# Chunk-wise first stage, longer q/k pipeline, softmax sums partly on VectorE, residual loads on GpSimd's queue and earlier down-projection weights, in one kernel

## The chip, the cores and the metric

The kernel runs on the eight cores of one Trainium2 chip. Each core works on one sample of the batch with its own copy of the weights; the cores exchange nothing. The metric is the device time of the slowest core in microseconds (us).

A core has TensorE (PE in the views: matmuls; PEld is its weight load), VectorE (DVE), ScalarE (ACT), GpSimd (POOL) and SyncE (SP). Transfers are issued from an engine's queue: in this kernel from SP (`DMA("sp", ...)`) and GpSimd (`DMA("pq", ...)`), after the change also from ScalarE (`"aq"`). A queue issues in program order: an issue that waits holds back those behind it.

## The reference, cut to what matters

```python
for i in range(DEPTH):                                   # 2 layers
    mod_l = (silu_c @ w_mod[i] + b_mod[i])               # six vectors of 2048
    h_l = modulate(x, g_pre_mix[i], mod_l[:, 0], mod_l[:, 1])
    q_l, k_l, v_l, f_l = split_proj(h_l @ w_in[i])       # 8 q heads, 2 k, 2 v, 8 Fourier groups
    q_l = apply_rope(rms_norm(q_l, q_norm[i]), cos, sin)
    k_l = apply_rope(rms_norm(k_l, k_norm[i]), cos, sin)
    ...
    attn_l = latent_attention(q_l, k_l, v_l, k_c, v_c)   # softmax over 2048 + 256 keys
    four_l = fourier_mix(f_l, w_four[i])                 # 2-D DFT, then a map per group
    mix_l = merge_groups(attn_l, four_l, g_attn_out[i], g_four_out[i], w_out[i])
    x_new = x + mod_l[:, 2] * rms_norm(mix_l, g_post_mix[i])
    ...                                                  # the 256 context tokens likewise, in layer 0
    h_l = modulate(x, g_pre_ffn[i], mod_l[:, 3], mod_l[:, 4])
    y_l = conv_glu(h_l, w_up[i], conv_w[i], conv_b[i], w_down[i])   # 2048 -> 2 x 5632 -> 2048
    x = x + mod_l[:, 5] * rms_norm(y_l, g_post_ffn[i])
```

## The kernel before

Activations lie with the channels on the partitions: 2048 channels are 16 slices of 128. The 2304 tokens are five chunks: four of 512 (the latent tokens) and one of 256 (context). `hy[c]` holds the normed and modulated input of chunk c, 16 KB per partition; it is later overwritten by the concatenated group outputs and by the input of the channel mixing. A 128-channel output column of a projection over one chunk is 16 matmuls ("a unit" below).

The order on each engine is the order in which the program is written; a small scheduler adds semaphore waits where tiles share data or SBUF (all tiles have hand-given addresses, and many share them). `pipe.defer(n, fn)` puts `fn` off by n ticks; a tick is one unit. So work on a unit's result is written some units later.

Each layer runs six stages:

- **First stage** (`phase_A`). In layer 0 it begins with `prologue` (32 of 96 modulation items, each a weight tile of 512 KB and 16 matmuls of two columns, then `evac_A`) and `modulate0` (nine blocks of 256 tokens of x, one after the other: load, Square on ScalarE, sum by 16 matmuls with ones, `rstd` on ScalarE, multiply on VectorE, 16 writes of `hy` on ScalarE). Then the 18 columns of q, k and f (Fourier input), column by column over all five chunks, with four weight buffers `wqkf`; each weight's load is written at the column's first unit. A q or k unit goes through `qk_stage2` (sum of squares by a matmul, `rstd`, and `qn` on VectorE) one tick later and `qk_stage3` (pair swap by a matmul, rope on VectorE, for q a store to `QK` from two buffers `qo`) one tick after that. An f column ends with `f_fold` and `f_rest` and a store to `GCS`. Last come 18 V units (16 matmuls of 256 columns). In layer 0 the other 64 modulation items run between units (`modbg.step`). With the last column GpSimd's queue gets 16 copies `WOB`<-`wout` (HBM to HBM, f32 to bf16).
- **Fourier stage** (`phase_F`): loads `tabC`, `tabS` and the groups `gcs` on SP, matmuls, norms into `hy[c][:, 8:]`.
- **Attention** (`phase_T`): per query chunk four pairs of heads; per pair 18 key tiles: scores (`psb<-qT,kT`), Exp on ScalarE into `pT`, then `pT` with V and `pT` with ones (the softmax sum). At the end of a pair Ln and Exp of the sum, and two VectorE operations per head (`ao`, `sqa`); `finish` norms a chunk's eight heads.
- **Output projection** (`phase_O`): 16 columns per chunk with `wo` tiles on SP's queue; `tail`, one tick after a chunk, loads the residual `xr` in four quarters into two buffers, adds it on GpSimd, stores `R1`, and makes the next `hy`.
- **Up-projection** (`phase_U`): 44 columns of gate and value with `wup` tiles, convolution, GELU and product on ScalarE and VectorE, stores to `ACTL`. Modulation items of the next layer run between units.
- **Down-projection** (`phase_D`): per chunk 16 columns of 44 slices; a weight tile `wdn` holds a quarter column (11 slices, 352 KB), in ten buffers. Chunk 0's input `ab0` stays in SBUF, those of the other chunks are loaded (`ab`, four parts). `tail` adds the residual `xall` and, in layer 0, makes the next layer's input.

Lines 308, 311, 314, 317 and 320 of the views are the helpers for matmul, ScalarE, and VectorE's (and GpSimd's) three kinds of operations; line 323 issues transfers.

## Time and profile before

| | us |
|---|---|
| median of 3 runs | 7538.61 (7317.31 to 8098.9) |
| profiled execution, slowest core | 7324.78 |
| its span | 7323.2 |
| TensorE busy | 6313.8 (86%) |
| ScalarE busy | 2372.5 (32%) |
| VectorE busy | 2054.6 (28%) |
| GpSimd busy | 681.0 (9%) |
| on the chain that ended last: PE / DMA / DVE / ACT | 80% / 10% / 4% / 3% |

Stages in the profiled execution start at (us): prologue 0, first stage 316, Fourier 904, attention 1009, output projection 1470, up-projection 1850, down-projection 3277; layer 1: 4065, 4538, 4643, 5085, 5401, 6626. A wait counts only where TensorE has nothing else to do. Matmul ends are modelled, so the rate is read from a group's length over its count, not from the mean of one.

### The profile page before, as it was taken

What the parts mean: (1) busy time and instruction counts of PE and PEld (TensorE: products, weight loads), DVE (VectorE), ACT (ScalarE), POOL (GpSimd) and SP (SyncE); (2) the same over time, 40 slices, a digit from 0 to 9 for tenths busy, and PEclk for the clock granted to TensorE, in tenths of its full rate; (3) what the DMA queues carried; (4) which work ended last, traced back from release to release, by engine and by line L of the source; (5) the groups of instructions that cost most, each with busy time, mean ns of one, the idle gap of its engine ahead of it and who ended that gap; (6) DMA issues with size and microseconds to landing.
All of it is one profiled execution on the core that took longest, in us unless ns stands there. A gap on an engine that the chain in (4) does not pass through costs nothing.

```text
span 7323.2 us, 89318 instructions; the slowest of 8 cores (7264.1 to 7323.2 us)
## 1 busy us (share of the span) xinstructions
PE 6313.8 (86%) x33076; PEld 3035.0 (41%) x33076; DVE 2054.6 (28%) x2270; ACT 2372.5 (32%) x3702; POOL 681.0 (9%) x824
## 2 busy tenths in 40 slices
PE   1367689877999999989999696799789999998997
PEld 1234334333455555544445243333334444443443
DVE  0213231133333333330322333211243333330112
ACT  1512258745322222221223212586442222221111
POOL 1000000022100000000222100000230000000112
PEclk9688889998999999999999798899899999999999
DMA  8664610056556666326778444000564343335775
GB/s 154 133 111 88 120 43 12 15 185 207 117 109 112 117 114 112 75 50 206 260 243 251 132 73 111 30 18 30 192 171 79 64 79 71 72 72 166 226 228 170
DMA packets 325624, 882.34 MB, mean 120 GB/s; under 512 B 28496, under 2 KB 126672, under 8 KB 306896
## 3 DMA queue, kind: packets, MB, share of 16 engines
q0 software_dynamic: 71808, 358.12, 25.8%
q1 hardware_dynamic: 253392, 518.49, 22.6%
q8 instruction: 275, 4.51, 0.3%
q14 instruction: 149, 1.22, 0.1%
HBM read 1016.75 MB, written 200.02 MB: 166 GB/s over the span
## 4 chain that ended last, share of the span: by engine, by line
PE 80%; DMA 10%; DVE 4%; ACT 3%; issue 2%; SPq 1%; POOL 1%; ACTq 0%; DVEq 0%; POOLq 0%
PE psb L308 80%; DMA QK<-qo 2%; DMA wqkf<-wqkf 2%; DMA wo<-WOB 2%; DMA wm<-wmod 1%; DMA wdn<-WDB 1%; SPq L323 1%; ACT rs L311 1%; DVE ys L317 1%; DVE mixs L317 1%; POOL mixs L317 1%; DMA wmU<-wmod 1%; DVE xb L317 0%; ACT sq L311 0%; ACT rd L311 0%
## 5 line engine op out<-in xcount | busy, mean ns | idle before, releaser
L308 PE MATMUL psb<-ab,wdn 128*128 128x512 bf16 (+1 forms) x6336 | 1328.6, 369 | 82.6 <-DMA wdn<-WDB 82.4
L308 PEld LDWEIGHTS psb<-ab,wdn 128*128 128x128 bf16 x6336 | 621.9, 98 | 767.1 <-issue 99.8
L311 ACT ACTIVATE gbuf<-psb 128x512 f32<-128x512 f32 (+1 forms) x396 | 225.1, 569 | 1432.6 <-PE psb L308 1432.1
L311 ACT ACTIVATE pT<-psb 128x512 bf16<-128x512 f32 (+1 forms) x1168 | 625.6, 591 | 172.9 <-PE psb L308 172.8
L320 DVE CAST vbuf<-psb 128x512 bf16<-128x512 f32 (+1 forms) x396 | 260.7, 660 | 1409.1 <-PE psb L308 1409.1
L308 PE MATMUL psb<-hy__32_74,wup 128*128 128x512 bf16 x2816 | 627.0, 381 | 10.4 <-DMA wup<-wup 10.4
L308 PE MATMUL psb<-hy__35_77,wup 128*128 128x512 bf16 x2816 | 623.7, 380 | 0.0
L308 PE MATMUL psb<-hy__34_76,wup 128*128 128x512 bf16 x2816 | 622.4, 379 | 0.0
L308 PE MATMUL psb<-hy__33_75,wup 128*128 128x512 bf16 x2816 | 622.1, 379 | 0.0
L317 DVE TENSOR_TENSOR ys<-ys,rs 128x512 f32<-128x512 f32 (+1 forms) x144 | 230.5, 1671 | 1116.9 <-ACT rs L311 1116.9
L308 PE MATMUL psb<-pT,vt 128*128 128x512 bf16 (+1 forms) x1168 | 459.0, 393 | 74.7 <-ACT pT L311 68.3
L314 DVE SCALAR_TENSOR_TENSOR cbuf<-gbuf,cw,cbuf 128x2047 f32<-128x2047 f32 (+1 forms) x264 | 455.8, 1727 | 72.4 <-ACT cbuf L311 58.3
L308 PE MATMUL psb<-pT,ones 128*128 128x512 bf16 (+1 forms) x1168 | 458.7, 393 | 0.0
L308 PEld LDWEIGHTS psb<-hy__32_74,wup 128*128 128x128 bf16 x2816 | 276.5, 98 | 336.7 <-issue 16.9
L308 PEld LDWEIGHTS psb<-hy__35_77,wup 128*128 128x128 bf16 x2816 | 273.6, 98 | 325.5 <-issue 2.2
L308 PEld LDWEIGHTS psb<-hy__34_76,wup 128*128 128x128 bf16 x2816 | 273.3, 98 | 324.3
L308 PEld LDWEIGHTS psb<-hy__33_75,wup 128*128 128x128 bf16 x2816 | 272.6, 98 | 325.3
L311 ACT ACTIVATE sqd<-psb 128x512 bf16<-128x512 f32 (+1 forms) x144 | 82.1, 570 | 966.2 <-PE psb L308 966.2
L317 DVE TENSOR_TENSOR mixs<-mixs,rs 128x512 f32<-128x512 f32 (+1 forms) x288 | 243.5, 920 | 517.2 <-ACT rs L311 517.2
L308 PE MATMUL psb<-qT,kT 128*128 128x512 bf16 (+1 forms) x1168 | 354.2, 391 | 28.0 <-DMA qT<-QK 27.2
L317 POOL TENSOR_TENSOR mixs<-mixs,xr 128x512 f32<-128x512 f32 (+1 forms) x144 | 196.8, 1395 | 1893.4 <-DVE mixs L317 999.9
L317 POOL TENSOR_TENSOR xall<-ys,xall 128x512 f32<-128x512 f32 (+1 forms) x140 | 183.8, 1339 | 1163.2 <-DVE ys L317 1162.6
(149 smaller groups left out, 5990.6 us busy)
## 6 DMA issues: line engine op xcount, KB each, us to landing
wdn<-WDB SPq DMA_DIRECT2D x576, 352.0 KB, 4.1
wup<-wup POOLq DMA_DIRECT2D x88, 1024.0 KB, 8.7
wo<-WOB SPq DMA_DIRECT2D x144, 512.0 KB, 4.1
wm<-wmod POOLq DMA_DIRECT2D x96, 512.0 KB, 9.0
wmU<-wmod POOLq DMA_DIRECT2D x96, 512.0 KB, 6.3
WDB<-wdn POOLq DMA_DIRECT2D x32, 1408.0 KB, 16.0
ACTL<-ast SPq DMA_DIRECT2D x88, 384.0 KB, 3.2
ab<-ACTL SPq DMA_DIRECT2D x24, 1408.0 KB, 17.5
```

The costliest lines, as they stand in the source:

```text
L308: return S.op("pe", lambda e: e.matmul(out, lhsT, rhs, start=start, stop=stop), r, w)
L311: return S.op("act", lambda e: e.activation(out=out, in_=in_, func=func, **kw), r, w, relax=relax)
L314: return S.op("dve", lambda e: e.scalar_tensor_tensor(out=out, in0=in0, scalar=scalar, in1=in1, op0=op0, op1=op1), r, w, relax=relax)
L317: return S.op(eng, lambda e: e.tensor_tensor(out=out, in0=in0, in1=in1, op=op), r, w, relax=relax)
L320: return S.op("dve", lambda e: e.tensor_copy(out=out, in_=in_), r, w, relax=relax)
L323: return S.op(q, lambda e: e.dma_start(out=out, in_=in_), r, w)
```

## The change

In layer 0, `prologue` and `modulate0` are dissolved into `phase_A`: the same 32 items; blocks 0 and 1 of x are squared and scaled between them, and written to `hy[0]` after them (even slices on VectorE, odd on ScalarE). The first eight columns (both k, six q) then run chunk by chunk, with all eight weights in SBUF, and each chunk's four V units behind them; the next chunk's two x blocks are handled between these units. The second part runs the ten other columns (f with two q among them) column by column as before, from eight weight buffers. In layer 1 the first part is chunk by chunk too. `qn` gets six buffers, and `qk_stage3` is two (layer 0) or four ticks after `qk_stage2`; PSUM banks for units are four instead of three.

```diff
+        wb += [at(185728 + i * 4096, [128, 16, 128], BF16, "wqkf") for i in range(4)]
+        sqh = [at(92160 + i * 1024, [128, 512], BF16, "sqh") for i in range(2)]
+        qn = [at(a_, [128, 512], BF16, "qn") for a_ in (94208, 95232, 112640, 113664, 114688, 115712)]
+        qo = [at(116736 + i * 1024, [128, 512], BF16, "qo") for i in range(2)]
...
+        wv_t = at(174080, [128, 16, 256], BF16, "wv")
+        PA = (0, 1, 2, 7 if l else 6)
...
+                dst, dtok = qn[i % 6][:, :n], qn[i % 6].k()
...
+        P1 = [8, 9, 0, 1, 2, 3, 4, 5]
+        P2 = [10, 6, 11, 7, 12, 13, 14, 15, 16, 17]
+        order = P1 + P2
+        loaded = [0]
+
+        def load_w():
+            j = loaded[0]
+            loaded[0] += 1
+            DMA("pq", wb[j % 8][:, :, :], wqkf[l, order[j]], [], [wb[j % 8].k()])
...
-            w = wmap[cb]
-            pa = it % 3
+                return
+            w = wb[j % 8]
+            pa = PA[ucount[0] % 4]
+            ucount[0] += 1
...
+            def xapply(b):
+                if b >= 9:
+                    return
+                x_ = xb[b % 2]
+                t0, s = xbl[b]
...
+                for k in range(16):
+                    o_ = hy[c][:, k, u0:u0 + 256]
+                    if k % 2:
+                        apply_mod(0, 0, A1, s, o_, x_[:, k, :], k, [x_.k()], [hy[c].k(k)])
+                    else:
+                        j = k * 2 + s
+                        S.op("dve", lambda e, o_=o_, k=k, j=j: e.tensor_scalar(
+                            out=o_, in0=x_[:, k, :], scalar1=A1[0][:, j:j + 1], scalar2=m[:, j:j + 1],
+                            op0=ALU.mult, op1=ALU.add), [x_.k(), A1[0].k(), m.k("A")], [hy[c].k(k)], relax=True)
+                xload(b + 2)
...
+            DMA("sp", cc_t[:, :], cc[:, :], [], [cc_t.k()])
+            xload(0)
+            xload(1)
+            DMA("aq", bm_t[0][:, :], bmod2[0], [], [bm_t[0].k()])
+            DMA("aq", g2_t[0][0][:, :], g2[0, 0], [], [g2_t[0][0].k()])
+            ACT(silu_t[:, :], cc_t[:, :], AF.Silu, [cc_t.k()], [silu_t.k()])
...
+            modbg.plan(0, 0, 32, lambda: None)
+            modbg.step(10)
+            xsq(0)
+            xstat(0)
+            xsq(1)
+            modbg.step(4)
+            xstat(1)
+            modbg.step(12)
+            load_w()
+            modbg.step(2)
+            load_w()
+            modbg.step(2)
+            load_w()
+            modbg.flush()
+            modbg.evac_A(0)
+            xapply(0)
+            xapply(1)
+            DMA("aq", swp_t[:, :], swp_d[:, :], [], [swp_t.k()])
+            for l_ in range(DEPTH):
+                DMA("aq", qkn_t[l_][:, :], qkn[l_], [], [qkn_t[l_].k()])
+            load_rope("sp")
+            for _ in range(5):
+                load_w()
+            DMA("pq", wv_t[:, :, :], wv[0], [], [wv_t.k()])
...
+            for c in range(5):
+                b0, b1 = 2 * c + 2, 2 * c + 3
+                for j in range(8):
+                    unit(j, c)
+                    if j == 2:
+                        xsq(b0)
+                    elif j == 3:
+                        xstat(b0)
+                    elif j == 5:
+                        xsq(b1)
+                        xapply(b0)
+                    elif j == 6:
+                        xstat(b1)
+                if c < 4:
+                    vunits(c, lambda: xapply(b1))
+                else:
+                    vunits(c)
...
+        else:
+            for _ in range(8):
+                load_w()
+            for c in range(5):
+                for j in range(8):
+                    unit(j, c)
+                    if c == 0 and j == 0:
+                        load_rope("sp")
+                    if c == 1 and j == 7:
+                        DMA("pq", wv_t[:, :, :], wv[l], [], [wv_t.k()])
+                if c == 2:
+                    for c_ in range(3):
+                        vunits(c_)
+                elif c > 2:
+                    vunits(c)
+        DMA("pq", w4_t[:, :, :], w4[l], [], [w4_t.k()])
+        for _ in range(6):
+            load_w()
+        for j in range(8, 18):
+            if order[j] == 10:
+                pipe.defer(2, fold_tables)
+            for c in range(5):
+                unit(j, c)
+            if loaded[0] < 18:
+                load_w()
+                if loaded[0] == 18:
+                    for dc in range(16):
+                        DMA("pq", WOB[l, dc], wout[l, dc], [], [("WOB", l, dc)])
         pipe.flush()
```

Of layer 0's other 64 modulation items 48 move to attention and 16 to the up-projection (`evac_B` is split, `evac_C` new). In attention the heads run one after the other, two key tiles per step, the scores two steps ahead, with one Exp over two PSUM banks. Of a head's nine steps the first five are summed by VectorE in f32 (`acc`) and split into two bf16 parts (`ahi`, `alo`) which two matmuls with ones add; the last four are summed by matmuls as before. `qT`'s two buffers change places.

```diff
+        pT = [at(92160 + i * 2048, [128, 2, 512], BF16, "pT") for i in range(4)]
+        acc = [at(100352 + i * 4096, [128, 2, 512], F32, "acc") for i in range(2)]
+        ahi = [at(108544 + i * 1024, [128, 512], BF16, "ahi") for i in range(2)]
+        alo = [at(110592 + i * 1024, [128, 512], BF16, "alo") for i in range(2)]
+        ao = at(112640, [128, 8, 512], F32, "ao")
+        sqa = at(129024, [128, 8, 512], BF16, "sqa")
+        rd = [at(137216 + i * 2048, [128, 512], F32, "rd") for i in range(2)]
+        qT = [at(193920 - i * 8192, [128, 8, 512], BF16, "qT") for i in range(2)]
...
+        if not last:
+            modbg.setup([at(141312 + i * 4096, [128, 16, 128], BF16, "wmT") for i in range(4)])
+            modbg.plan(l, 32, 80, lambda: modbg.evac_B(l))
...
+            b = 2 * (idx % 2)
+            for u in range(2):
+                MM(ps[b + u][:, :n], kT[:, h // 4, (st_ + u) * 128:(st_ + u + 1) * 128], qT[qi % 2][:, h, :n], True, True,
+                   [kT.k(), qT[qi % 2].k()], [P(b + u)])
+            ACT(pT[idx % 4][:, :, :n], psall[:, b:b + 2, :n], AF.Exp, [P(b), P(b + 1)], [pT[idx % 4].k()], scale=scale)
...
+            for u in range(2):
+                MM(ps[po][:, :n], vt[:, st_ + u, (h // 4) * 128:(h // 4 + 1) * 128], p_[:, u, :n], j == 0 and u == 0,
+                   j == nj - 1 and u == 1, [vt.k(), p_.k()], [P(po)])
+            nd = ND if nj > ND else 0
+            if j >= nd:
+                for u in range(2):
+                    MM(ps[6][:, :n], ones_t[:, :], p_[:, u, :n], j == nd and u == 0, j == nj - 1 and u == 1,
+                       [ones_t.k(), p_.k()], [P(6)])
+            elif j == 1:
+                q_ = pT[(idx - 1) % 4]
+                TT(a_[:, :, :], q_[:, :, :], p_[:, :, :], ALU.add, [q_.k(), p_.k()], [a_.k()])
+            elif j > 1:
+                TT(a_[:, :, :], a_[:, :, :], p_[:, :, :], ALU.add, [a_.k(), p_.k()], [a_.k()])
+            if nd and j == nd - 1:
+                hi_, lo_ = ahi[hc % 2], alo[hc % 2]
+                TT(a_[:, 0, :], a_[:, 0, :], a_[:, 1, :], ALU.add, [a_.k()], [a_.k()])
+                CP(hi_[:, :], a_[:, 0, :], [a_.k()], [hi_.k()])
+                TT(lo_[:, :], a_[:, 0, :], hi_[:, :], ALU.subtract, [a_.k(), hi_.k()], [lo_.k()])
+            if nd and j == nj - 2:
+                for x_ in (ahi[hc % 2], alo[hc % 2]):
+                    MM(ps[6][:, :n], ones_t[:, :], x_[:, :n], False, False, [ones_t.k(), x_.k()], [P(6)])
...
+        for idx in range(N):
+            if idx + 2 < N:
+                s_step(idx + 2)
+            qi, h, j, nj, st_, hc = steps[idx]
+            if fin is not None and nj == 1:
+                finish(*fin)
+                fin = None
+            pv_step(idx)
...
+            if fin is not None and (idx == N - 1 or (h == 0 and j == 2)):
+                finish(*fin)
+                fin = None
+            if not last and j % 4 == 3:
+                modbg.step(1)
+        if not last:
+            modbg.flush()
```

In the output projection the `xr` loads move to GpSimd's queue, the first two at column 13, the others behind the adds that free their buffers; a following chunk's squares are summed one tick later.

```diff
                 for q in range(4):
                     x_ = xr[q % 2]
-                    DMA("sp", x_[:, :, :n], src[:, 4 * q:4 * q + 4, t0:t0 + n], [(sname, c, q)], [x_.k()])
                     for j in range(4):
                         dc = 4 * q + j
                         TT(mx[:, dc, :n], mx[:, dc, :n], rs_t[0][:, :n], ALU.mult, [mx.k(dc), rs_t[0].k()], [mx.k(dc)])
                         TT(mx[:, dc, :n], mx[:, dc, :n], x_[:, j, :n], ALU.add, [mx.k(dc), x_.k()], [mx.k(dc)], eng="pool")
+                    if q < 2:
+                        load_x(c, q + 2)
...
+            more = 1 if bi + 1 < nb else 0
...
-                pipe.defer(3 + q, lambda q=q: stats(q))
-            pipe.defer(7, second)
+                pipe.defer(3 + more + q, lambda q=q: stats(q))
+            pipe.defer(7 + more, second)
...
+        def load_x(c, q):
+            t0, n = CH[c]
+            DMA("pq", xr[q % 2][:, :, :n], src[:, 4 * q:4 * q + 4, t0:t0 + n], [(sname, c, q)], [xr[q % 2].k()])
...
+                if dc == 13:
+                    load_x(c, 0)
+                    load_x(c, 1)
```

The weights of the down-projection get a class of their own (ten buffers as before, in another order); the first five are loaded at the last column of the up-projection, whose two `wup` buffers change places. The first three columns of the first chunk run their quarters 0 to 2 ahead of the quarters 3.

```diff
+            self.t = [at(a, [128, 11, 128], BF16, "wdn")
+                      for a in (191168, 193984, 196800, 184320, 187136, *range(45056, 45056 + 5 * 2816, 2816))]
+            self.seq = [(dc, q) for dc in range(3) for q in range(3)] + [(dc, 3) for dc in range(3)]
+            self.seq += [(dc, q) for dc in range(3, 16) for q in range(4)]
+            self.seq += [(dc, q) for _ in range(nb - 1) for dc in range(16) for q in range(4)]
...
-            modbg.plan(l + 1, 0, 96, lambda: (modbg.evac_A(l + 1), modbg.evac_B(l + 1)))
+            modbg.plan(l, 80, 96, lambda: modbg.evac_C(l))
+            modbg.plan(l + 1, 0, 96, lambda: (modbg.evac_A(l + 1), modbg.evac_B(l + 1), modbg.evac_C(l + 1)))
...
+            if fc == NFC - 1:
+                if bg:
+                    modbg.flush()
+                dw = DownW(l)
+                for _ in range(5):
+                    dw.load()
...
-        for _ in range(NQ):
-            load_wq()
+        def quarter(pa, dc, q, n, a):
+            w = dw.use()
+            for f in range(11):
+                fc = 11 * q + f
+                MM(ps[pa][:, :n], w[:, f, :], a[:, fc, :n], fc == 0, fc == NFC - 1, [w.k(), a.k(q)], [P(pa)])
+            dw.load()
+
+        for _ in range(5):
+            dw.load()
         load_x(0)
...
+            if bi == 0:
+                for dc in range(3):
+                    for q in range(3):
+                        quarter(dc, dc, q, n, a)
...
                 pa = cnt % 4
-                for q in range(4):
-                    w = wq[(cnt * 4 + q) % NQ]
-                    for f in range(11):
-                        fc = 11 * q + f
-                        MM(ps[pa][:, :n], w[:, f, :], a[:, fc, :n], fc == 0, fc == NFC - 1, [w.k(), a.k(q)], [P(pa)])
-                    load_wq()
+                for q in ((3,) if bi == 0 and dc < 3 else range(4)):
+                    quarter(pa, dc, q, n, a)
```

The order of instructions at the places that matter. TensorE at the first units of layer 0, before: `hy__32` to `hy__36` are chunks 0 to 4, `wqkf_81` and up the weight buffers, `wm` the modulation weights.

```order
L308 MATMUL psb<-sq_112,ones_43 128x256 x16
L308 MATMUL psb<-silu_60,wm_106 128x2 x16
L308 MATMUL psb<-silu_60,wm_107 128x2 x16
L308 MATMUL psb<-hy__32_74,wqkf_81 128x512 x16
L308 MATMUL psb<-silu_60,wm_108 128x2 x16
L308 MATMUL psb<-hy__33_75,wqkf_81 128x512 x16
L308 MATMUL psb<-sqh_87,ones_43 128x512
```

The same place after the change, TensorE from the last modulation item on:

```order
L309 MATMUL psb<-silu_60,wm_122 128x2 x16
L309 MATMUL psb<-hy__32_74,wqkf_81 128x512 x16
L309 MATMUL psb<-hy__32_74,wqkf_82 128x512 x16
L309 MATMUL psb<-sqh_89,ones_43 128x512
L309 MATMUL psb<-hy__32_74,wqkf_83 128x512 x16
L309 MATMUL psb<-sqh_90,ones_43 128x512
L309 MATMUL psb<-hy__32_74,wqkf_84 128x512 x16
L309 MATMUL psb<-qn_91,swp_44 128x512
L309 MATMUL psb<-sqh_89,ones_43 128x512
L309 MATMUL psb<-sqx_115,ones_43 128x256 x16
```

One chunk now meets weight after weight, and the sums of the next x block (`sqx`) stand between units. TensorE at the end of layer 0's first stage, before: the V units (`wv`) stand ahead of the first Fourier table.

```order
L308 MATMUL psb<-wv_104,hy__35_77 128x256 x64
L308 MATMUL psb<-wv_104,hy__36_78 128x256 x32
L308 MATMUL psb<-tabC_118,gcs_120 128x512 x9
```

And after, where the last f column's last unit (weight buffer 1) and its folds stand there:

```order
L309 MATMUL psb<-hy__36_78,wqkf_82 128x256 x16
L309 MATMUL psb<-csw_104,fT_107 128x256
L309 MATMUL psb<-csn_105,fR_109 128x256
...
L309 MATMUL psb<-csw_104,fT_107 128x128
L309 MATMUL psb<-csw_104,fT_107 128x256 x2
L309 MATMUL psb<-tabC_128,gcs_130 128x512 x9
```

The V units have left this place. SP's queue where layer 0's down-projection begins, before (`ast` is the product of a column, on its way to `ACTL`):

```order
L323 DMA ACTC<-ast_162 128x256
L323 DMA wdn_171<-WDB 128x1408
L323 DMA wdn_172<-WDB 128x1408
...
L323 DMA wdn_180<-WDB 128x1408
L323 DMA xall_196<-R 128x16x512
L323 DMA ab_170<-ACTL 128x5632 x4
L323 DMA wdn_171<-WDB 128x1408
```

And after:

```order
L324 DMA ACTC<-ast_181 128x256
L324 DMA wdn_190<-WDB 128x1408
...
L324 DMA wdn_194<-WDB 128x1408
L324 DMA ACTL<-ast_182 384x1x512
L324 DMA ACTC<-ast_182 128x256
L324 DMA wdn_195<-WDB 128x1408
...
L324 DMA wdn_199<-WDB 128x1408
L324 DMA xall_216<-R 128x16x512
L324 DMA ab_200<-ACTL 128x5632 x4
L324 DMA wdn_190<-WDB 128x1408
```

Five of the ten first tiles moved ahead of the last column's stores; the eleventh stands behind `xall` and `ab` as it did.

## Rows read from the trace of the kernel before

**Rows 1.** Busy time by stage: length, busy us (count) of each engine, clock, DMA share.

```profile
0.00:316.09 316.09, 53.06 (x881) 42.10 (x882) 40.30 (x12) 114.20 (x174) 27.36 (x55) 0.79 0.76 153
316.09:903.70 587.61, 403.16 (x2775) 220.71 (x2775) 158.91 (x244) 114.86 (x211) 42.10 (x81) 0.84 0.58 105
1008.64:1470.34 461.70, 415.56 (x1816) 179.12 (x1817) 70.70 (x112) 362.19 (x682) 0.00 (x0) 0.94 0.04 13
1470.34:1849.95 379.61, 292.03 (x1424) 142.21 (x1424) 131.77 (x136) 185.65 (x303) 103.37 (x82) 0.88 0.64 202
4064.71:4538.37 473.66, 351.78 (x1711) 173.19 (x1712) 171.02 (x256) 116.55 (x215) 41.30 (x71) 0.87 0.42 90
```

**Rows 2.** Waits of TensorE, each in its stage: total us, times, longest.

```profile
PE psb L308 <- DMA wqkf<-wqkf: 112.6, 9, 14.2
PE psb L308 <- DVE qn L314: 79.4, 16, 38.1
PE psb L308 <- DMA wo<-WOB: 81.9, 6, 21.3
PE psb L308 <- DMA wo<-WOB: 45.9, 4, 16.0
PE psb L308 <- DMA qT<-QK: 19.0, 1, 19.0
```

**Rows 3.** Timeline of TensorE, prologue: start, length, operation, count, idle before.

```profile
130.67 0.56 PE L308 MATMUL psb<-silu,wm 128*128 128x2 bf16 x16 [3.55 <-DMA wm<-wmod]
316.09 6.02 PE L308 MATMUL psb<-hy__32_74,wqkf 128*128 128x512 bf16 x16 [14.24 <-DMA wqkf<-wqkf]
```

**Rows 4.** Groups by form: count, busy us, mean ns of one, idle before.

```profile
L317 DVE TENSOR_TENSOR xb<-xb,rs 128x4096 f32<-128x4096 f32 x9 | 39.8, 4425 | 135.0 <-ACT rs L311 135.0
L311 ACT ACTIVATE sq<-xb 128x4096 bf16<-128x4096 f32 x9 | 32.4, 3601 | 30.2 <-DMA xb<-xt 30.2
L311 ACT ACTIVATE hy__32_74<-xb,modt,A 128x256 bf16<-128x256 f32 x32 | 15.9, 586 | 9.2 <-DVE xb L317 9.2
```

**Rows 5.** Timeline of TensorE in layer 0 while the `WOB` copies run.

```profile
777.66 0.58 PE L308 MATMUL psb<-qn,swp 128*128 128x512 bf16 x1 [17.04 <-DVE qn L314]
```

**Rows 6.** TensorE's V units of one chunk; transfers: count, KB, median us to landing.

```profile
893.22 7.15 PE L308 MATMUL psb<-wv,hy__35_77 128*128 128x256 bf16 x64
...
tabC<-dftc SPq DMA_DIRECT2D x2, 2308.5 KB, 9.2
tabS<-dfts SPq DMA_DIRECT2D x2, 2048.0 KB, 14.3
```

**Rows 7.** Attention: chain of waits; ScalarE's timeline; groups by form.

```profile
1064.89 25.20 PE psb L308 x108
1092.16 25.20 PE psb L308 x108
1148.66 23.57 PE psb L308 x108
...
1150.11 1.09 ACT L311 ACTIVATE pT<-psb 128x512 bf16<-128x512 f32 x2 [0.23 <-PE psb L308]
1173.48 2.04 ACT L311 ACTIVATE pT<-psb 128x512 bf16<-128x512 f32 x4
...
L317 DVE TENSOR_TENSOR sqa<-ao 128x512 bf16<-128x512 f32 x64 | 44.3, 692 | 6.7
L317 DVE TENSOR_TENSOR ys<-ys,rs 128x512 f32<-128x512 f32 x128 | 214.6, 1747 | 1043.1 <-ACT rs L311 1043.1
```

**Rows 8.** Start of layer 0's down-projection: timelines of TensorE and of SP's queue.

```profile
3295.84 21.60 PE L308 MATMUL psb<-ab,wdn 128*128 128x512 bf16 x88 [18.93 <-DMA wdn<-WDB]
3336.75 7.38 PE L308 MATMUL psb<-ab,wdn 128*128 128x512 bf16 x22 [14.34 <-DMA wdn<-WDB]
...
3291.72 5.64 SPq L323 DMA_DIRECT2D wdn<-WDB  x10
3312.07 107.79 SPq L323 DMA_DIRECT2D wdn<-WDB  x43
```

340 lines of the change are left out of this document (151 added, 189 removed).

## Prediction

> **What bounds the kernel now.** I read the busy time by stage first [rows 1]. Outside the projections up and down TensorE has breaks: the prologue has TensorE busy for 53 of 316 us, layer 0's first stage for 403 of 588, attention for 416 of 462 at a granted clock of 0.94, the output projection for 292 of 380. So TensorE is the bound wherever nothing makes it wait, and what an edit is worth is the wait it takes from TensorE in its own stage. Then I read who ended those waits [rows 2]: in the first stages the q/k/f weights and VectorE's `qn`, in the output projection only `wo`. One 128x512 matmul in a dense stretch costs 23.57/108 = 0.218 us [rows 7], a 256-wide one about 0.11; all sums of TensorE work below use these two.
>
> **The change, part by part.** The sum is made against the profiled execution: span 7323.2 us, 1.6 us around it, 7324.8 in all. The median of the three runs shown, 7538.6, lies 2.9% above that.
>
> *First stage of layer 0.* Before, the first unit's matmul starts at 316.09 us, though the 32 modulation items it needs are done at 131.2 [rows 3]; between them lie nine blocks of x, one at a time, at 20.5 us (Square 3.60, multiply 4.43, sixteen 0.586 us writes [rows 4], and the matmuls and two small ScalarE steps between). After, two blocks are ready when the items are, and their writes are split over two engines: 8 x 0.586 = 4.7 us for each block. The items are bound by transfers (transfers busy 0.76 of that window [rows 1]); three q/k weights now come among them (about +9 us), the small constants leave (about -8). First matmul: 131 + 10 = 141 us. TensorE's work from there: 18 columns x 4 chunks x 16 = 1152 matmuls x 0.218 = 251, context 32, V 32, q/k statistics and swaps 20, folds 17, statistics of seven x blocks 12: 364 us. Stalls I add: three chunk ends where the second x block comes late (its chain after the statistics is 1 + 4.4 + 4.7 us plus the q/k work queued ahead, against 11 us of cover: 5 us, 7 with the lower clock after it) 21; first chunk, where weights, rope tables and two x blocks all load, 15; ScalarE's 3.6 us squares in front of q/k work 8. The 112.6 us of waits for weights [rows 2] go: a weight now serves eight units apart, seven others stand loaded. The WOB copies still meet q stores: before, one such stall was 17.04 us of TensorE, four of them 57 [rows 5]. After, the copies are queued behind the 18th weight, which waits for the unit group of column 6, so column 7's stores fall among them; five f units hide about half: 27 us. Stage end 141 + 364 + 71 = 576.
>
> *What V covered.* Before, 18 V units (4.5 x 7.15 = 32 us) stood between the last weights and the Fourier tables, and TensorE did not wait there [rows 6]. Now the last column does; `tabC` shares SBUF with the weight buffers 0 and 1, which the last two columns use, and on SP's queue it stands behind the last GCS store. So it starts some 6 us after the last unit, the tables need 9.2 and 14.3 us [rows 6], and in layer 0 one more table part and `gcs` follow: 25 us, in layer 1 22 us. Lower bound 0 if another cover appears, upper 32. The Fourier stage starts at 601 instead of 903.7: **-302** (bounds -250 to -345).
>
> *Layer 1's first stage* takes 473.7 us [rows 1] for 320 us of the same matmuls. Of its waits 79.4 are for `qn` [rows 2]: swaps asked for one unit after the norm. Two to four units later this wait goes, but not the piece that the WOB copies cause (38.1 of the 79.4 in one wait), taken as 35. Start 18 (the previous layer's tail on VectorE stays), first weight of the second part 4, clock and small waits 17: 394, so -80; with the table gap +22: **-58** (-20 to -115).
>
> *`qT` elsewhere in SBUF.* Its two waits, 27 us in all (8.2 and 19.0), go, but the Fourier norms on VectorE now stand before the first adds: **-17** (0 to -27).
>
> *Attention.* A pair of heads takes 27.27 us, 25.20 of it matmuls, 23.57 at full clock [rows 7]: 13.64 per head. Now TensorE has 18 + 18 + 10 = 46 matmuls instead of 54: 10.0 us. ScalarE's 1024-wide Exp isn't in the trace: four 512-wide ones take 2.04 in a row, two 1.09 [rows 7], so a wide one costs at most 1.09; below, 0.9 (one start saved). I take 1.0: 9 x 1.0 + 1.2 = 10.2 us. VectorE: four adds of 1024 at up to 2 x 0.692, three and two ops of 0.692: 9.0 us. No engine is free by much, and the half-steps alternate (Exp ends last in the first five steps, TensorE in the last four), so I take 11.1 per head in layer 1 and 11.4 in layer 0, which also gets 48 modulation items (0.56 us each [rows 3], half behind Exp). The range is 10.2 to 13.0. Behind the adds waits TensorE (the two halves of the sum at step 7) and ScalarE (a `pT` buffer, four of them). `finish` puts eight 0.75 us VectorE ops ahead of the next head's adds: some 8 us per chunk, 27 per layer. 32 x 2.54 - 28 = 53; 32 x 2.24 - 27 = 45: **-98** (-28 to -180).
>
> *Output projection.* On SP, `wo` loads stand behind `xr` loads that wait for GpSimd's adds; TensorE loses 81.9 and 45.9 us [rows 2]. On GpSimd's own queue the loads follow the adds that free them, and `wo` runs ahead. GpSimd has 103 of 380 us of work [rows 1], so the issues (below 1 us each) find room. TensorE's work is 282 and 250 us, so at most 98 and 66 can go: I take 88 and 60, **-148** (-128 to -164). By the Trainium skill, "DMA: Bandwidth & Descriptors", section "Issuing engines are not separate DMA queues", transfers run on the same 16 engines whichever engine issues them; were the wait one of bandwidth, the gain would be 0, a rival below.
>
> *Early down-projection weights.* TensorE idles 18.93 us before the first and 14.34 before the eleventh weight tile [rows 8]. Five tiles now load during the last up-projection column, so the first wait goes. But tile 11 is issued, as before, behind 4 MB of `xall` and four `ab` loads, and it landed 24.5 us after its issue at 3312.07. Tiles are used in the same number, so the stage can't pass that point sooner than tile 11 lands: only 1.76 of some 13 MB leave the queue ahead of it, with 45 us from the first issue at 3291.72 to it [rows 8], 45 x 1.76/13 = 6 us. **-12** in two layers (0 to -61). The Trainium skill, "DMA: Bandwidth & Descriptors", section "Queues, rings and completion order", says that each DMA engine takes one ring's descriptors in order. By that rule the early tiles move the stall and don't remove it; the trace's late eleventh tile agrees.
>
> *Up-projection, layer 0*: 16 modulation items moved in, 16 x 0.56 = **+9**.
>
> Sum: -302 - 58 - 17 - 98 - 148 - 12 + 9 = -626, so 7324.8 - 626 = 6699: **6700 us**, -8.5%.
>
> **The rivals.**
> *Attention gains nothing*: the adds, the wide Exp and the wait for the split sum hold a head at 13.6. For: three engines within 10% of each other. Against: each has 3 us of room in 13.6. Time 6700 + 98 = 6800.
> *The chunk-wise stage is bound by the vector engines*: per chunk VectorE has 37 us (8 x 2.8 of q/k, 2 x 4.4, 16 small writes) and ScalarE 34 against 41.5 of TensorE; with 20 us lost per chunk end instead of 7, and a further 50 to copies and tables, 6700 + 90 = 6790 to 6850.
> *The output projection's wait is bandwidth*: then 6700 + 148 = 6848. Against: its transfers are busy 0.64 of the time [rows 1].
> *Early weights do all they say*, that is the transfers behind don't matter: -61 instead of -12, 6650.
> *Slower*: VectorE's adds are slowed as `ys` is beside GpSimd, 1.747 against 0.692 us [rows 7]. A head would then take four adds of 3.5, three and two ops of 1.75: 22.7 us; 64 x (22.7 - 13.64) = +580, against -528 of the rest, and `finish` another 9 x 15: 7500. It is slower than before from 21.9 us per head. Against: GpSimd was idle in attention (0.00 [rows 1]) and gets only transfers to issue.
>
> **How the numbers follow.** Forecast 0.63; attention gains nothing 0.12; chunk-wise stage bound by vector engines 0.12; bandwidth 0.04; early weights 0.05; VectorE slowed 0.04, half of it past +2%. The forecast's own range, with the bounds above not all on one side, is 6590 to 6830. The range 6570 to 6900 takes in the first four rivals and, at its top, a median 2.9% above an undisturbed run, as the one shown. Faster by over 2% (about what can be told from no change) 0.95, within 0.03, slower 0.02.
>
> **What would show it.** First unit's matmul near 141 us; Fourier tables' matmul near 600 with a wait of some 20 us for `tabC` or `gcs` before it; no `wqkf` waits inside the first part; heads of 11 to 11.5 us with VectorE busy about 80%; no `wo` waits; in the down-projection no wait for the first tile and one of 20 to 30 us soon after. Wrong would be a first matmul after 170, heads over 13, or a down-projection that starts without any wait.

## The result, and the profile after

The changed kernel takes 6939.42 us in its profiled execution (span 6937.8), before took 7324.78 (7323.2). The ratio of the two kernels is 0.9485, with an interval of 0.9444 to 0.9525: 5.15% less. The forecast was 6700 (6570 to 6900), so the direction was right and the size too large by 239 us, 39 us beyond the range. (The medians, 6988.15 and 7429.24, hold executions in which one die ran at a lower clock; everything below is read without them, and where a profile had such a die, in the runs `e9_tables` and `e13_stat_later`, it is read on a core of the other die, 2 and 1.)

By stage, from the first matmul of each, both layers together where two are named. Before, attention and the down-projection began with waits of TensorE (8.2 and 19.0 us for `qT`, 18.9 and 14.9 for `wdn`), which the change removes; they are counted to these stages, as in the forecast. (So counted, layer 1's down-projection began at 6630 us before; the list of stages ahead has 6626.)

| us | before | after | change | forecast |
|---|---|---|---|---|
| layer 0: prologue, first stage and Fourier | 1000.5 | 791.7 | -208.8 | -302 |
| layer 1: first stage and Fourier | 559.8 | 497.6 | -62.2 | -58 |
| attention, with the waits for `qT` | 930.0 | 885.7 | -44.3 | -115 |
| output projection | 696.2 | 622.4 | -73.8 | -148 |
| up-projection | 2656.0 | 2668.3 | +12.3 | +9 |
| down-projection | 1480.8 | 1472.1 | -8.7 | -12 |
| sum | 7323.2 | 6937.8 | -385.4 | -626 |

Three stages hold the miss: layer 0's first stage, attention and the output projection. Of attention's 44 us 27 are the waits for `qT`, so attention itself gained 17 where 98 were forecast. Busy time by stage after the change, beside [rows 1] (length, busy us and count of TensorE, its weight load, VectorE, ScalarE, GpSimd, then the mean granted clock, transfers' share, GB/s): prologue, first stage, attention and output projection of layer 0, first stage of layer 1.

```profile
0.00:141.62 141.62, 24.40 (x545) 20.33 (x545) 12.48 (x15) 14.86 (x16) 22.08 (x45) 0.70 0.96 169
141.62:693.09 551.47, 390.24 (x2087) 210.32 (x2088) 204.65 (x310) 175.99 (x299) 13.55 (x27) 0.86 0.41 93
791.70:1241.81 450.11, 377.69 (x2329) 166.24 (x2329) 289.61 (x353) 332.57 (x386) 23.66 (x46) 0.98 0.38 67
1241.81:1588.20 346.39, 294.99 (x1425) 144.21 (x1424) 132.10 (x136) 186.82 (x304) 115.28 (x100) 0.95 0.69 222
3809.95:4219.59 409.64, 330.77 (x1711) 168.89 (x1712) 165.21 (x256) 116.70 (x216) 38.31 (x64) 0.92 0.45 101
```

The first stage has 390 us of TensorE's work in 551: 161 us are waits. The waits of TensorE, beside [rows 2] (total us, times, longest): layer 0's first stage, its output projection, layer 1's attention.

```profile
PE psb L309 <- DVE qo L315: 75.0, 3, 67.6
PE psb L309 <- DMA gcs<-GCS: 29.8, 1, 29.8
PE psb L309 <- ACT sqx L312: 21.4, 7, 10.2
PE psb L309 <- DVE t L318: 16.6, 6, 3.9
...
PE psb L309 <- ACT sqb L312: 39.9, 15, 4.8
PE psb L309 <- DMA wo<-WOB: 11.5, 2, 7.1
...
PE psb L309 <- ACT pT L312: 78.0, 67, 6.7
```

None of the large ones is among those of [rows 2]: `wqkf` is gone from layer 0's list and `wo` has nearly gone, but `qo`, `sqb` and `pT` stand there now. A single wait of 67.6 us is most of the first. Layer 0's transfers at that place, 433 to 516 us (count, KB, median us to landing; above them the two kinds of queues with packets, MB and share of the 16 engines' time):

```profile
q0 software_dynamic: 656, 8.91, 93.6%
q1 hardware_dynamic: 576, 0.52, 2.1%
...
WOB<-wout POOLq DMA_DIRECT2D x16, 512.0 KB, 45.6
...
QK<-qo SPq DMA_DIRECT2D x3, 128.0 KB, 48.8
```

A store of 128 KB takes 48.8 us to land while the 16 `WOB` copies hold the engines for 93.6% of the time. There are two `qo` buffers, so VectorE stops at the third store, and TensorE behind it (start, length, engine, operation, count, idle before):

```profile
485.56 0.69 DVE L318 TENSOR_TENSOR qo<-t,t 128x512 bf16<-128x512 f32 x1 [42.99 <-DMA QK<-qo]
...
516.65 3.57 PE L309 MATMUL psb<-hy__35_77,wqkf 128*128 128x512 bf16 x8 [67.65 <-DVE qo L315]
```

VectorE in one head of layer 1's attention (start, length, operation, count, idle before):

```profile
4452.95 0.69 DVE L318 TENSOR_TENSOR ao<-psb,rd 128x512 f32<-128x512 f32 x1 [3.44 <-ACT rd L312]
4453.75 0.69 DVE L318 TENSOR_TENSOR sqa<-ao 128x512 bf16<-128x512 f32 x1
4454.35 1.22 DVE L318 TENSOR_TENSOR acc<-pT,pT 128x1024 f32<-128x1024 bf16 x1
4455.74 1.22 DVE L318 TENSOR_TENSOR acc<-acc,pT 128x1024 f32<-128x1024 f32 x1 [0.17 <-DVE acc L318]
...
4461.20 0.69 DVE L318 TENSOR_TENSOR alo<-acc,ahi 128x512 bf16<-128x512 f32 x1
4465.33 0.69 DVE L318 TENSOR_TENSOR ao<-psb,rd 128x512 f32<-128x512 f32 x1 [3.44 <-ACT rd L312]
```

A head takes 4465.33 - 4452.95 = 12.38 us. VectorE works for 8.9 of them and then waits 3.44 for the reciprocal `rd` of the head's end, with the next head's adds queued behind `ao`. What stands between the last part of the split sum, `alo`, and `rd` are a matmul with ones, the scores and one Exp that ScalarE has queued ahead of it:

```profile
4462.04 0.38 PE L309 MATMUL psb<-alo,ones 128*128 128x512 bf16 x1
...
4462.99 1.02 ACT L312 ACTIVATE pT<-psb 128x1024 bf16<-128x1024 f32 x1 [0.89 <-PE psb L309]
4463.92 0.59 ACT L312 ACTIVATE rd<-psb 128x512 f32<-128x512 f32 x1
4464.60 0.63 ACT L312 ACTIVATE rd<-rd 128x512 f32<-128x512 f32 x1
```

### The profile page after: what moved, and what is told of

Same layout as the page of the kernel before. It is cut to its first block, busy times and chain, and to the rows that moved or that the text cites. A ratio compares the mean times of both kernels' runs of the same rounds, so it can differ in the third digit from the quotient of the medians.

```text
span 6937.8 us, 87030 instructions; the slowest of 8 cores (6902.2 to 6937.8 us)
## 1 busy us (share of the span) xinstructions
PE 6171.8 (89%) x32564; PEld 2962.1 (43%) x32564; DVE 2531.5 (36%) x2792; ACT 2275.2 (33%) x3046; POOL 699.8 (10%) x860
## 4 chain that ended last, share of the span: by engine, by line
PE 75%; DMA 8%; DVE 8%; ACT 4%; issue 2%; SPq 1%; POOL 1%; another core or an unknown queue 0%; ACTq 0%; DVEq 0%; POOLq 0%
PE psb L309 75%; DMA QK<-qo 2%; DVE mixs L318 2%; DVE acc L318 2%; ACT pT L312 2%; ACT rd L312 1%; DMA wm<-wmod 1%; DMA wdn<-WDB 1%; SPq L324 1%; DVE ys L318 1%; POOL mixs L318 1%; DVE ao L318 1%; DMA wmU<-wmod 1%; ACT rs L312 1%; DMA xb<-xt 1%
## 5 line engine op out<-in xcount | busy, mean ns | idle before, releaser
L309 PE MATMUL psb<-ab,wdn 128*128 128x512 bf16 (+1 forms) x6336 | 1325.7, 369 | 72.0 <-DMA wdn<-WDB 71.8
L312 ACT ACTIVATE pT<-psb 128x1024 bf16<-128x1024 f32 (+1 forms) x584 | 572.4, 1014 | 208.4 <-DVE acc L318 118.8
L309 PE MATMUL psb<-hy__32_74,wup 128*128 128x512 bf16 x2816 | 627.7, 381 | 11.5 <-DMA wup<-wup 11.5
L309 PE MATMUL psb<-hy__34_76,wup 128*128 128x512 bf16 x2816 | 622.4, 379 | 0.0
L318 DVE TENSOR_TENSOR mixs<-mixs,rs 128x512 f32<-128x512 f32 (+1 forms) x288 | 284.4, 1062 | 397.5 <-ACT rs L312 397.5
L309 PE MATMUL psb<-pT,vt 128*128 128x512 bf16 (+1 forms) x1168 | 351.4, 383 | 6.5 <-DVE ao L318 6.5
L312 ACT ACTIVATE cbuf<-gbuf,cbt,cw 128x2048 f32<-128x2048 f32 (+1 forms) x132 | 210.6, 1595 | 230.7 <-DVE cbuf L315 220.8
L312 ACT ACTIVATE cbuf<-cbuf 128x2304 f32<-128x2304 f32 (+1 forms) x88 | 177.4, 2016 | 318.7 <-DVE cbuf L315 318.7
```

The costliest lines, as they stand in the source:

```text
L309: return S.op("pe", lambda e: e.matmul(out, lhsT, rhs, start=start, stop=stop), r, w)
L312: return S.op("act", lambda e: e.activation(out=out, in_=in_, func=func, **kw), r, w, relax=relax)
L318: return S.op(eng, lambda e: e.tensor_tensor(out=out, in0=in0, in1=in1, op=op), r, w, relax=relax)
```

## The experiments

All but the last three start from the changed kernel. The diffs are cut: "..." stands for lines left out, and the remarks behind # are this text's. A time is the lowest of a kernel's executions, pairs are layer 0 / layer 1, and rows of waits are TensorE's (total us, times, longest) unless another engine is named.

**The copies.** `e1_wob_attn` issues them one per head in attention.

```diff
-                if loaded[0] == 18:
-                    for dc in range(16):
-                        DMA("pq", WOB[l, dc], wout[l, dc], [], [("WOB", l, dc)])
...
+            if j == 0 and hc < 16:                      # in phase_T's loop
+                DMA("pq", WOB[l, hc], wout[l, hc], [], [("WOB", l, hc)])
```

> The changed kernel, with one thing moved: the 16 WOB copies are issued one per head during attention instead of all at once in the first stage. Theory 1, that q stores queue behind the copies and hold VectorE, and through it TensorE: the waits of 67.65 us in layer 0 and 34.3 and 5.2 us in layer 1 go, the first stages take 470 to 485 instead of 551.5 and 365 to 372 instead of 409.6, attention stays within 10 us per layer because its transfers are busy for 0.04, and the time is 100 to 125 us under the changed kernel's. Rival: the stores wait for one another through the two qo buffers whatever else moves; then the first stage keeps most of the 67.65 and the time changes by less than 30. Second rival: issuing 16 copies from GpSimd beside VectorE's adds makes the adds slower; attention then grows by 20 to 50 us per layer and takes half of the gain back.

6867.3 us. First stage of layer 0 485.7 us, of layer 1 410.0: only one layer gained. In layer 1 the copies have nothing to wait for on GpSimd's queue (no modulation weights lie between), so they ran right behind the last `wqkf` load, where they had been. TensorE's largest wait in layer 1's first stage stayed:

```profile
PE psb L309 <- DVE fR L321: 34.2, 2, 33.0
```

That made layer 1 a control for layer 0. `e8_wob_anchored` lets each copy wait for a finished head:

```diff
...                                                     # taken out of the first stage as above
+            if j == 1 and 2 <= hc < 18:
+                DMA("pq", WOB[l, hc - 2], wout[l, hc - 2], [ao.k((hc - 2) % 8)], [("WOB", l, hc - 2)])
```

> The changed kernel, with the WOB copies one per head in attention in both layers, each waiting for a finished head, so that they can't run ahead. In the earlier run layer 1's copies had nothing to wait for in GpSimd's queue and ran in the first stage as before; its wait of 33 us stayed. Theory 1 (q stores queue behind the copies): layer 0's first stage takes 480 to 490 us as in that run, layer 1's 360 to 375 instead of 410, attention within 10 us per layer, the time 100 to 120 us under the changed kernel's. Rival, that layer 1's wait of 33 us is of another cause: its first stage stays at 405 to 410. Second rival, copies beside VectorE's adds slow attention: 20 us or more per layer.

6834.2 us. First stages 481.6 / 365.6, and attention 450.7 / 435.7, as without the copies (450.1 / 435.6). Busy time of layer 0's first stage and attention and of layer 1's first stage:

```profile
141.50:623.10 481.60, 385.62 (x2086) 208.88 (x2087) 204.69 (x310) 176.25 (x299) 5.81 (x11) 0.92 0.33 89
723.10:1173.80 450.70, 376.68 (x2330) 166.16 (x2330) 289.57 (x353) 332.57 (x386) 32.13 (x62) 0.98 0.48 86
3747.60:4113.20 365.60, 326.32 (x1712) 168.02 (x1713) 165.76 (x256) 117.18 (x216) 30.62 (x48) 0.96 0.33 90
```

And its transfers from 430 to 480 us, in layer 0's second part:

```profile
QK<-qo SPq DMA_DIRECT2D x6, 128.0 KB, 2.0
```

2.0 us instead of 48.8: the copies were the cause, worth 70 us in layer 0 and 44 in layer 1, and in attention they cost nothing.

**Attention.** `e2_nd0` takes VectorE's sums back; a chunk's norm then needs another bank than 6.

```diff
-        ND = 5
+        ND = 0
...
-                finish(*fin)
+                finish(*fin, bk=6 if idx == N - 1 else 4 + (hc + 1) % 2)
```

> The changed kernel, with the softmax sums all by matmuls again (no adds on VectorE; the sums of a chunk's eight heads go to another bank). TensorE then has 54 matmuls per head, 11.6 us, instead of 46, 10.0. Theory 1, that a head is held at 12.38 us by a loop (reciprocal, then ao and sqa, then the adds of the next head, which free the pT buffers that Exp waits for): heads of 12.0 to 12.6 us and attention within 12 us per layer of the changed kernel, so the adds bring nothing as they stand. Rival: TensorE still is the bound and every matmul counts; heads of 13.6 to 14.0, attention 40 to 50 us longer per layer.

6875.8 us; attention 427.7 / 394.0. Neither theory: it is shorter by 22 and 42 us. Layer 1's attention:

```profile
4288.40:4682.40 394.00, 388.38 (x1762) 169.98 (x1762) 72.19 (x112) 328.65 (x362) 0.49 (x1) 0.99 0.04 14
```

TensorE is busy for 388 of 394 us. So with heads one by one and the wide Exp attention is 34 and 47 us shorter than before (461.7 / 441.2, without the two `qT` waits), in layer 0 with 48 modulation items more, and the adds gave most of that back. A part of it is the granted clock, 0.99 here: before, a pair of heads took 27.27 us at 0.94 and 25.58 at 1.00 (lines under "Attention" in the next section). `e3_ao_late` keeps them and puts `ao` and `sqa` behind the next head's split sums, the chunk's norm one head later:

```diff
-            TT(ao[:, h, :n], ps[po][:, :n], r_[:, :n], ALU.mult, ...)
-            TT(sqa[:, h, :n], ao[:, h, :n], ao[:, h, :n], ALU.mult, ...)
...
+            lates.append(late)          # both, run at step 4 of the next head
...
-            if fin is not None and (idx == N - 1 or (h == 0 and j == 2)):
+            if fin is not None and (idx == N - 1 or (h == 1 and j == 1)):
```

> The changed kernel, with ao and sqa of a head put on VectorE behind the adds of the next head, and a chunk's norm one head later. Theory 1 (the loop through ao, sqa and the adds holds a head at 12.38 us): heads of 10.9 to 11.4 us, attention 30 to 45 us shorter per layer, the time 60 to 90 us under the changed kernel's. Rival: ScalarE's Exps and TensorE in turn, with two pairs of score banks, hold a head; it stays at 12.2 to 12.4 and the time within 15 us.

6879.0 us; attention 424.6 / 398.0. A head now:

```profile
4439.81 0.69 DVE L318 TENSOR_TENSOR sqa<-ao 128x512 bf16<-128x512 f32 x1
4442.02 1.23 DVE L318 TENSOR_TENSOR acc<-pT,pT 128x1024 f32<-128x1024 bf16 x1 [1.51 <-ACT pT L312]
...
4453.20 1.23 DVE L318 TENSOR_TENSOR acc<-pT,pT 128x1024 f32<-128x1024 bf16 x1 [1.51 <-ACT pT L312]
```

11.18 us, as the order theory says, and VectorE no longer waits for `rd`. The stage gained 25 and 38 us where 30 to 45 were expected: from the last `ao` of a chunk to the first of the next it takes 19 us (about 20 in the changed kernel), some 8 more than from head to head. `e7_late_spread` also spreads a chunk's eight norm operations, two per head, over heads 1 to 4.

```diff
-                STT(hy[c][:, h, :], ao[:, h, :n], ...)
...
+                norms.append(norm1)         # the same operation, put off
...
+                run_norms(2)                # at step 4, ahead of run_lates()
```

> The changed kernel, with ao and sqa behind the adds of the next head, as in the run before that did so, and the eight norm operations of a chunk spread two by two over the next chunk's heads 1 to 4. In that earlier run a head took 11.17 us, but a chunk's end cost 10 us more. Theory 1, that this is VectorE's 5.4 us of norm operations in front of the adds: chunk ends cost 3 to 4 us, attention 365 to 375 us in layer 1 and 390 to 405 in layer 0 (435.6 and 450.1 in the changed kernel), below the 394.0 and 427.7 of sums by matmuls. Rival, that the chunk's end is the sum over eight heads on TensorE and the wait for the new queries: attention stays at 395 and 423.

6829.2 us; attention 402.9 / 377.4, now shorter than with the sums by matmuls: over a chunk's end it takes 13 us instead of 19. `e12_pt6` asks whether it is the order or the buffers, with six `pT` buffers in the old order.

```diff
-        pT = [at(92160 + i * 2048, ...) for i in range(4)]
+        pT = [at(a, ...) for a in (92160, 94208, 96256, 98304, 176128, 178176)]
...                                                     # idx % 4 becomes idx % 6
```

> The changed kernel with six pT buffers instead of four, everything in its old order. Theory 1, that a head is held because an add that stands late behind ao and sqa keeps a pT buffer which ScalarE's Exp of four steps later wants: with six buffers the Exps run on, heads of 11.1 to 11.7 us instead of 12.38, attention 20 to 40 us shorter per layer, nearly as with ao and sqa put behind the adds. Rival, that the split sums (ahi, alo) come too late for the two matmuls of step 7: TensorE waits for alo instead, heads stay within 0.2 us of 12.38.

6938.9 us, attention 453.3 / 436.2: no gain. TensorE's waits in layer 1 moved from `pT` to the split sums:

```profile
PE psb L309 <- ACT pT L312: 37.3, 36, 5.4
PE psb L309 <- DVE ahi L321: 28.7, 31, 4.3
PE psb L309 <- DVE alo L318: 13.2, 31, 0.8
```

Two more buffers don't shorten a head; another order on VectorE does.

**Output projection.** `e5_xr_sp` puts the loads back on SP.

```diff
-            DMA("pq", xr[q % 2][:, :, :n], ...)
+            DMA("sp", xr[q % 2][:, :, :n], ...)
```

> The changed kernel, with the xr loads back on SP's queue (at the places where the change issues them). Theory 1, that moving them took away the wait for wo and a part of it came back as a wait for sqb: the wo waits return (60 to 100 us in layer 0, 30 to 50 in layer 1), the sqb waits shrink from 39.9 and 18.6 to under 10 each since GpSimd's adds have the time, and the output projection takes 370 to 385 us (now 346) and 300 to 318 (now 276). Rival, that the sqb waits come from the later sums and not from the missing wait: both waits add up, 390 us and more in layer 0.

6990.9 us; the stage takes 374.1 / 299.4. Layer 0:

```profile
PE psb L309 <- DMA wo<-WOB: 75.5, 6, 19.3
PE psb L309 <- ACT sqb L312: 6.7, 4, 4.4
```

So the move takes 64 us of `wo` waits from layer 0 and gives 33 of `sqb` waits back: 28 / 23 us net. The other 23 of the stage's 74 stay with the loads on SP too (the change issues them two columns before the chunk's end and sums the squares later); they were not taken apart. `e4_squares` writes the tail's squares every second column:

```diff
-                pipe.defer(2 + q, lambda q=q: squares(q))
-                pipe.defer(3 + more + q, lambda q=q: stats(q))
-            pipe.defer(7 + more, second)
+                pipe.defer(4 + 2 * q if more else 2 + q, lambda q=q: squares(q))
+                pipe.defer(5 + 2 * q if more else 3 + q, lambda q=q: stats(q))
+            pipe.defer(12 if more else 7, second)
```

> The changed kernel, with the squares of the output projection's tail written every second column instead of every column (from the fourth on), so that GpSimd's adds are done before ScalarE comes to them. Theory 1, that the wait for wo was replaced by TensorE waiting for ScalarE, whose column squares sqb stand behind tail squares that wait for GpSimd's adds: of the sqb waits of 39.9 and 18.6 us all but those of the last chunk (15 us in layer 0, none in layer 1) go, the stage is 25 to 35 us shorter in layer 0 and 15 to 25 in layer 1. Rival: GpSimd's 16 adds per chunk are the pace whatever the order, and the wait comes back at the norm or at the start of the up-projection; the sum of the stages changes by less than 10 us.

6879.1 us; the stage takes 310.8 / 247.7 (346.4 / 276.0), the up-projection behind it 11 us more in layer 0 and nothing in layer 1 (in the joined kernel below the 11 are not there). Layer 0's waits for `sqb`:

```profile
PE psb L309 <- ACT sqb L312: 5.3, 3, 3.3
```

The order was it: ScalarE's squares of the chunk before stood in front of the column's own and waited for GpSimd's adds.

**Down-projection.** `e6_down` moves `xall` behind column 4 of the first chunk and a chunk's four `ab` loads behind columns 5, 7, 9 and 11 of the chunk before.

```diff
-        load_x(0)
...
-                load_ab(bi + 1)
...
+                if bi == 0 and dc == 4:
+                    load_x(0)
+                if bi + 1 < nb and dc in (5, 7, 9, 11):
+                    load_ab(bi + 1, (dc - 5) // 2)
```

> The changed kernel, with the loads of xall and of the next chunks' ab spread over columns 4 to 11 of a chunk's down-projection instead of standing ahead of the eleventh weight tile. Theory 1, that the eleventh and following weight tiles land late because 9.6 MB of xall and ab go ahead of them: the wdn waits of 7.0 and 20.9 us in layer 0 and 3.0 and 20.8 in layer 1 go, the stages are 20 to 28 us shorter each, 40 to 55 us in all. Rival, that a weight tile alone cannot be brought in the 2.4 us that TensorE needs for it and the wait moves to later columns: under 15 us in all.

6890.5 us; the stages take 764.7 / 664.8 (785.2 / 686.8), 42 us less. In layer 1 this is left (23.8 in the changed kernel):

```profile
PE psb L309 <- DMA wdn<-WDB: 3.7, 1, 3.7
```

In layer 0 one long wait for `wdn` stays, 18.9 us near the stage's end; it was 18.4 before and 18.6 after the change. There the tile is issued behind three loads of 2 MB each, `xall` and two `hy` for the next layer. By the queue's order it may be the same kind of stall; no run moved these loads.

**Tables.** `e9_tables` puts V units back at the end of the first stage and loads `tabc` and `gcx` behind five `gcs`.

```diff
-                if c < 4:
+                if c < 3:
                     vunits(c, lambda: xapply(b1))
...
-                    for c_ in range(3):
-                        vunits(c_)
...
+        for c in ((0, 1, 2) if l else (3,)):         # behind the last column
+            vunits(c)
```

> The changed kernel, with V units put back at the end of the first stage (chunk 3 in layer 0, chunks 0 to 2 in layer 1) and the small tables and gcx of layer 0 loaded behind the first five gcs. Theory 1, that the V units had hidden the loads of tabC, tabS and gcs: the gcs waits of 29.8 and 18.1 us before the first table matmul fall to 8 to 14 in layer 0 (7 us of cover, and 10 us of loads moved back) and 0 to 4 in layer 1 (21 us of cover); first stage plus Fourier stage 13 to 22 us shorter in layer 0 and 13 to 18 in layer 1. Rival, that the loads start only when the last V units are done, or that taking the V units from between the chunks costs as much there: within 6 us per layer.

First and Fourier stage together take 644.0 / 480.9 us (650.1 / 497.6). Layer 1 gained 17, its `gcs` wait is 5.0. Layer 0's 6 us are within the spread of these stages over the runs that leave them alone (644.8 to 654.1), and its wait is still 24.7; what is late there was not followed.

**All joined.** `e10_joined` has `e4`, `e6`, `e7`, `e8` and `e9` in one.

> All repairs joined: copies one per head in attention, ao and sqa behind the adds with the norms spread, squares every second column, xall and ab spread, V units at the end of the first stage. If the causes lie in different stages and don't meet, the gains add: 107 (copies), 105 (attention), 53 (squares, net), 42 (down-projection) and 30 (tables) make 337, so 6600 us. Rival, that they share a resource (the copies now run beside slower or faster adds, the stages shift onto one another's transfers): 6640 to 6720.

6587.4 us, beside 7308.1 of before on that chip: about 0.901 (no interval is on record), and 352 us under the changed kernel. Alone the parts gained 105 (`e8`), 110 (`e7`), 60 (`e4`), 49 (`e6`) and, by its stages, 23 (`e9`), 347 in all: the gains add. Busy time of layer 0's attention and output projection, then of layer 1's first stage, attention and output projection:

```profile
714.40:1115.70 401.30, 363.13 (x2330) 166.25 (x2330) 289.61 (x353) 331.73 (x386) 32.09 (x62) 0.99 0.56 97
1115.70:1425.80 310.10, 286.75 (x1425) 140.91 (x1425) 123.63 (x136) 181.19 (x302) 115.07 (x100) 0.97 0.75 246
3622.20:3972.00 349.80, 326.27 (x1711) 168.07 (x1712) 165.59 (x256) 117.10 (x216) 30.62 (x48) 0.97 0.34 94
4060.00:4438.60 378.60, 342.18 (x1506) 139.46 (x1506) 283.85 (x336) 321.90 (x362) 8.31 (x17) 0.98 0.17 37
4438.60:4686.60 248.00, 245.48 (x1136) 110.82 (x1135) 100.82 (x104) 143.03 (x231) 87.63 (x76) 1.00 0.74 243
```

**How many steps on VectorE.** On the joined kernel, `e11_joined_nd3` sums three steps there and `e14_joined_nd6` six (`ND = 3` and `6`; `ao` follows the split sums).

> The joined kernel, with three steps of a head summed by VectorE instead of five; TensorE then has 50 matmuls per head (10.8 us) instead of 46 (9.9), VectorE 2.8 us less. Theory 1, that ScalarE and VectorE hold a head of 11.17 us rather than TensorE: attention within 6 us per layer of the joined kernel. Rival, that TensorE's work decides again: 20 us or more longer per layer; second rival, that VectorE's adds still decide: 10 us or more shorter per layer.

> The joined kernel, with six steps of a head summed by VectorE instead of five: 44 matmuls per head instead of 46, one more add of 1.4 us. Three steps made attention 19 us longer in layer 1 with the waits of TensorE unchanged at 36 us, which says that TensorE's work sets the head. Theory 1, that this goes on: attention 8 to 14 us shorter per layer than 401 and 379. Rival, that five steps is the point where VectorE and ScalarE take over (VectorE would have 10.3 us of a head's 11.2, and the split sums come one step later, at the matmuls that want them): attention equal within 4 us or up to 25 us longer per layer.

6638.8 and 6624.5 us (the second 0.9061 of before, 0.9035 to 0.9088); attention 424.8 / 397.5 and 417.6 / 397.5, against 401.3 / 378.6 with five. With three the waits for `pT` are the same and TensorE's 4 more matmuls per head, 4 x 0.216 x 32 = 28 us, show as 19 to 24: the rival that TensorE's work decides. With six its 2 fewer matmuls per head would save 14 us, but TensorE waits for the split sums, which it did not with five; in layer 1:

```profile
PE psb L309 <- DVE alo L318: 12.1, 29, 0.4
PE psb L309 <- DVE ahi L321: 6.7, 28, 0.7
```

These 19 us are not the whole of it, and the rest was not followed; of the three counts tried five is the best, as the second run's rival had it.

**The first part's order.** `e13_stat_later`, on the joined kernel, sums the x blocks one unit later behind the Squares.

```diff
-                    elif j == 3:
+                    elif j == 4:
                         xstat(b0)
...
-                    elif j == 6:
+                    elif j == 7:
                         xstat(b1)
```

> The joined kernel, with the sums of a chunk's two x blocks one unit later (behind the fifth and the eighth unit instead of the fourth and seventh). Theory 1, that TensorE's waits for sqx (1.8 us at each of seven sums, 10.5 in the first chunk) are there because a Square of 3.6 us, queued behind a unit's own squares, cannot be done within one unit of 3.6 us: all but the first chunk's go, the first part is 9 to 13 us shorter, the time 6575 to 6580. Rival, that the chunk's pace is VectorE's (33 us of work and the wait t in 51 us per chunk), which now gets its x block later: the wait moves to the next chunk's first unit, nothing gained or 5 to 10 us lost.

6595.9 us, no gain (6587.4); the first stage takes 469.5 us (471.6). The `sqx` waits have gone, and this stands first in the list:

```profile
PE psb L309 <- DVE t L318: 26.3, 9, 17.5
```

ScalarE's `sqh` stands there too, with 8.1. In the joined kernel `t` was 15.0, `sqh` 0.6 and `sqx` 21.7. The chunk's pace is not set by a sum put too early; the waits that took its place are for VectorE and ScalarE.

## Why the prediction missed, step by step

- *First matmul at 141 us, items bound by transfers*: right, 141.62.
- *TensorE's 364 us in layer 0's first stage*: right at full clock (the stage's matmul columns at 0.218 us per 512 make 362), but TensorE was busy for 390.2 at a granted clock of 0.86. From its first matmul to the tables' the forecast had 460 us and it took 551.5: these 26 us more, for which the sum had 2 at each of three chunk ends, and waits of 161 where it had 27 + 44 + 25 = 96.
- *The WOB copies, 27 us*: the term that was most mis-sized in that stage. The step took four waits of the kernel before, 57 us, and let five f units hide half. But the stall is no sum of store waits: once a third store was due, it lasted as long as the copies did. These began at 433, the last landed at 515.8 and TensorE went on at 516.65; five f units ahead of column 7 hid 16 of those 83 us. It cost 67.6, or 70 by `e8_wob_anchored`. In layer 1 the 35 that were taken for it measured 44.
- *Other stalls of layer 0's first stage, 44 us*: with the copies away some 65 are left in the first stage's list of waits. Counted from 0, chunks 1 and 2 take 51.3 us each for 42 of work and chunk 3 takes 45.2 for 40, so 9, 9 and 5 are lost where 7 each were taken; the first chunk takes 71.8 and loses 30 where 15 were taken. That is the rival of the vector engines in its place, at a fraction of its price. The table gap was sized about right: 29.8 for 25, and 18.1 for 22.
- *Layer 1's first stage and Fourier, -58*: right, -62.
- *`qT`, -17*: -27. Both waits went and nothing came back for them.
- *Attention, -98*: -17, the largest miss of all. The failed step is "no engine is free by much ... so I take 11.1". It added each engine's work and not the loop through them: `rd`, `ao`, `sqa`, four adds of 1.39, the split, the matmul that adds it, the last Exp, `rd` again make 12.38. A head took 12.38 in layer 1 instead of 11.1, and 12.78 in layer 0, where modulation items stand between, instead of 11.4: 32 x 1.28 + 32 x 1.38 = 85 us. That the order makes the loop is shown by `e3_ao_late`: with `ao` and `sqa` behind the adds a head takes 11.18. The durations were right (adds 1.22 and 0.17 of gap for at most 1.38, Exp 1.02 for 1.0), and so was the base for most pairs: in layer 1 too most take 27.27, and only four, three of them right behind a chunk's end, 25.6 (the first `ao` of three pairs, before; the granted clock is 1.00 from the first line to the second and 0.94 from there to the third):

```profile
4781.93 0.69 DVE L317 TENSOR_TENSOR ao<-psb,rd 128x512 f32<-128x512 f32 x1 [11.71 <-ACT rd L311]
...
4807.51 0.69 DVE L317 TENSOR_TENSOR ao<-psb,rd 128x512 f32<-128x512 f32 x1 [22.69 <-ACT rd L311]
...
4834.78 0.69 DVE L317 TENSOR_TENSOR ao<-psb,rd 128x512 f32<-128x512 f32 x1 [24.39 <-ACT rd L311]
```

  The rival "attention gains nothing", at 0.12, is close to what came, through the cause it named, though a head took 12.4 to 12.8 and not 13.6.
- *Output projection, -148*: the mechanism was right, the `wo` waits fell from 81.9 and 45.9 to 11.5 and 2.4. What failed is that the time would be TensorE's. The old wait had covered ScalarE's squares, which wait for GpSimd; uncovered they cost 39.9 and 18.6. Layer 0 kept 11.5 of waits for `wo`, and TensorE was busy for 295.0 us where 282 were taken, at a granted clock of 0.95; 39.9 + 11.5 + 13 is its whole miss of 64.
- *Early down-projection weights, -12*: right, -8.7, through the eleventh tile: in layer 0 it is used 54.0 us after the stage's start instead of 59.8, behind a wait of 20.9 where 20 to 30 was forecast.

```profile
3024.71 12.03 PE L309 MATMUL psb<-ab,wdn 128*128 128x512 bf16 x55
3043.72 14.10 PE L309 MATMUL psb<-ab,wdn 128*128 128x512 bf16 x55 [6.98 <-DMA wdn<-WDB]
3078.75 4.16 PE L309 MATMUL psb<-ab,wdn 128*128 128x512 bf16 x11 [20.93 <-DMA wdn<-WDB]
```

  The Trainium skill, "DMA: Bandwidth & Descriptors", section "Queues, rings and completion order", says that each DMA engine takes one ring's descriptors in order. The late tile agrees, and `e6_down` shows it: with the loads ahead of it moved, the wait of 20.9 is gone.
- *The other rivals*: VectorE's wide adds were not slowed (1225 ns each against the 3.5 us of the slower case), the `wo` wait was not bandwidth (`e5_xr_sp` brings it back with the same loads on SP's queue), and the early weights did not do all they say.
- *Up-projection, +9*: 9.5 in layer 0 as counted, and 2.8 in layer 1.

## What to carry to other kernels

Price a stage by its loop, not by its busiest engine: follow one buffer or one scalar from engine to engine until it comes back, and add every operation that stands in order between. A wait that is removed uncovers what it hid; ask which engine was late behind it, and by how much, before the whole wait is booked as gain. TensorE's work at full clock is a lower bound: here 362 us of it took 390. A background transfer goes where the transfers are idle, and it needs something to wait for there, or it runs as early as its queue lets it.

## What the runs showed of the hardware

A store of 128 KB took 48.8 us beside sixteen HBM-to-HBM copies and 2.0 without them. The rows on transfers above say how it may come about. GpSimd's queue moved 656 packets in those 83 us, and one of its transfers was the last `wqkf` load. What that load has alone is seen in `e8_wob_anchored` from 430 to 480 us:

```profile
q0 software_dynamic: 144, 0.52, 6.9%
```

So the copies had 656 - 144 = 512 packets, of 16.4 KB, and the 576 packets beside them had 0.9 KB; that is 32 and 36 for each of the 16 engines, nearly one for one, and a packet of the copies took, as an estimate, (0.936 x 83 - 0.069 x 50) / 32 = 2.3 us. The Trainium skill, "DMA: Bandwidth & Descriptors", section "Queues, rings and completion order", says that an engine takes turns between queues packet by packet. The counts agree with that: a store in small packets waits out a large one at each turn. No run changed the size of the packets, so this stays a reading.

The same copies, one per head, landed in 5.3 us each in layer 1's attention and did not slow VectorE's adds beside them (1225 ns with and without).

The clock that was granted rose where waits went. Layer 1's first stage had 0.87 before, 0.92 after the change and 0.96 with the copies away (the rows above and [rows 1]), and TensorE was busy for 351.8, 330.8 and 326.3 us with the same 1711 matmuls. So some 25 of the 108 us which that stage gained from before to `e8_wob_anchored` stand in no list of waits. Why the clock is granted so, no run here shows.
